# Expert layer of a two-layer encoder step: token rows moved by indirect transfers, expert weights held as whole slabs

### Which function is being tuned?

```python
def _moe(h, router, wg, wu, wd):
    logits = jnp.einsum('bld,de->ble', h, router).astype(jnp.float32)
    top_v, top_i = lax.top_k(logits, TOP_K)              # 2 of 8
    gates = jax.nn.softmax(top_v, axis=-1)
    dense_gate = jnp.sum(jax.nn.one_hot(top_i, N_EXPERTS) * gates[..., None], axis=-2)
    out = jnp.zeros_like(h)
    for e in range(N_EXPERTS):                           # silu(h wg) * (h wu), then wd
        out = out + dense_gate[..., e:e + 1] * _swiglu(h, wg[e], wu[e], wd[e])
    return out
# in the layer: h = rms(x) * (1 + sc2) + sh2;  x = x + g2 * _moe(h, ...)
```

### What was edited?

- **Weights.** The ring has seven slots of a whole slab, 128 x 12 KB (1.5 MB). One transfer fills one slab; it waits until the down part of the slab seven places before has been split. A unit is now read across two slabs, in one instruction where they lie side by side and in two where the ring wraps (pairs 3 and 10 of an item).
- **Tokens in.** The normed tokens are copied once, unsplit, and stored as rows in HBM (`h_rows`). From `pick`, TensorE makes four columns per slot (gate, token row, prompt row, sample row); VectorE turns them into row numbers, out of range where a slot has none; POOL fetches the rows of an item with one indirect transfer into `gtok`. `pick` is plain float32 now.
- **Tokens out.** x is transposed to rows and stored into the output before the experts; g2 is spread over the partitions (`g2row`). An item's output is scaled by the slots' gates on the way out of PSUM (`gate_rows`), multiplied by g2 of either group (`gate_features`, in steps 2 and 3 of the next item), and added to the output rows in HBM by two indirect transfers that add (`add_rows`). `acc`, `scatter`, `y_rest`, and the final transposes and copies go.

```diff
@@ SP @@
+            def expert(i, e):
+                for s in range(NFX):
+                    if not isinstance(i, int) or s >= RAW:
+                        sp.wait_ge(sem("u_lo_done"), unit(i, (s - RAW) // 2 + 1, 2, 1))
+                    r = raw_at(s)
+                    slab = e * NFX + s
+                    src = w_moe[slab] if isinstance(slab, int) else w_moe[bass.ds(slab, 1)].rearrange("a p n -> p (a n)")
+                    sp.dma_start(xring[:, r * SLABW:(r + 1) * SLABW], src).then_inc(raw_full[r], 16)
@@ helpers @@
+        def raw_parts(p, c):
+            first, c0 = (2 * p, D * c) if c < 2 else (2 * (p - 1) % NFX, 2 * D)
+            a, b = raw_at(first) * SLABW, raw_at(first + 1) * SLABW
+            if b == a + SLABW:
+                return [(slice(0, UNITW), tiles(xring[:, a:a + 2 * SLABW], 2)[:, :, c0:c0 + D])]
+            return [(slice(0, D), xring[:, a + c0:a + c0 + D]), (slice(D, UNITW), xring[:, b + c0:b + c0 + D])]
@@ TensorE @@
+                if l == DEPTH - 1:                      # after modulation(("n2", l)), before h2_ready
+                    for g, (t0, n) in enumerate(TB):
+                        for f in range(2):
+                            o = use(("xt", g, f))
+                            for k in range(4):
+                                last = nc.tensor.transpose(o[0:n, 128 * k:128 * k + 128],
+                                                           xT[:, (4 * f + k) * T + t0:(4 * f + k) * T + t0 + n], ident)
+                            full(last, ("xt", g, f))
...
 def slots(i):
-                for g, (t0, n) in enumerate(TB):
-                    nc.tensor.transpose(banks[6][:, t0:t0 + n], pick[0:n, g, :].bitcast(F32), ident[0:n, 0:n])
-                    last = mm(banks[7][:, 0:1], pick[0:n, g, :].bitcast(F32), gatei[0:n, g, bass.ds(nth(i, 1), 1)],
+                    last = mm(banks[6][:, 0:4], pick[0:n, g, :], slot_cols[0:n, g, bass.ds(nth(i, 1), 1), :],
                               start=g == 0, stop=g == 2)
@@ TensorE, item @@
-                    if 2 <= p < 6 and not first:
-                        scatter(after(i, -1), range(2 * p - 4, 2 * p - 2))
-                    if p == 7:
-                        slots(i)
-                    if p in (9, 10) and more:
-                        gather(after(i, 1), p - 9)
+                    if p == 6 and more:
+                        slots(after(i, 1))
                     if p in (11, 12) and more:
                         turn_tokens(after(i, 1), p - 11)
@@ ScalarE @@
+            def gate_rows(i):                           # where round_y was
+                act.wait_ge(sem("u_used"), nth(i, UNITS, UNITS + 3))
+                act.wait_ge(sem("slot_set"), nth(i, 1, 1))
+                act.wait_ge(sem("x_stored"), 48)
+                for u in range(2):
+                    A(y_tok[:, 512 * u:512 * u + 512], banks[4 + u][:, :], ACT.Copy, scale=slot_gate[:, 0:1]
+                      ).then_inc(sem("y_read"), 1)
@@ VectorE @@
+            def set_slots(i):
+                if not (isinstance(i, int) and i == 0):
+                    dve.wait_ge(sem("rows_added"), nth(i, 32))
+                dve.wait_ge(sem("slot_rows_ready"), nth(i, 1, 1))
+                v.tensor_copy(row_to[:, :], slot_next[:, 1:3])
+                v.tensor_copy(slot_gate[:, :], slot_next[:, 0:1]).then_inc(sem("slot_set"), 1)
+            def gate_features(i, g):
+                for u in range(2):
+                    dve.wait_ge(sem("y_read"), nth(i, 2, u + 1))
+                    part = slice(512 * u, 512 * u + 512)
+                    v.tensor_tensor(y_add[:, g, part], y_tok[:, part], g2row[:, g, part], ALU.mult
+                                    ).then_inc(sem("rows_gated"), 1)
@@ VectorE, item @@
-                    if p == 1 and not first:
-                        y_rest(after(i, -1))
-                    if 3 <= p < 7 and not first:
-                        add_scattered(after(i, -1), range(2 * p - 6, 2 * p - 4))
+                    if p in (2, 3) and not first:
+                        gate_features(after(i, -1), p - 2)
+                    if p == 5:
+                        if more:
+                            choose(after(i, 1))
+                        if not first:
+                            set_slots(i)
+                    if p == 7 and more:
+                        slot_rows(after(i, 1))
@@ GpSimd @@
+            def fetch_tokens(i):
+                pool.wait_ge(sem("slot_rows_ready"), nth(i, 1, 1))
+                if not (isinstance(i, int) and i == 0):
+                    pool.wait_ge(sem("tokens_turned"), nth(i, 2))
+                pool.indirect_dma_start(gtok, None, h_rows, bass.IndirectOffsetOnAxis(row_from[:, 0:1], 0),
+                                        bounds_check=T - 1, oob_is_err=False).then_inc(sem("tokens_fetched"), 16)
+            def add_rows(i):
+                for g, last in ((0, SEQ - 1), (1, DEC - 1)):
+                    pool.wait_ge(sem("rows_gated"), nth(i, 4, 2 * g + 2))
+                    pool.indirect_dma_start(y_out[g], bass.IndirectOffsetOnAxis(row_to[:, g:g + 1], 0), y_add[:, g], None,
+                                            bounds_check=last, oob_is_err=False, compute_op=ALU.add
+                                            ).then_inc(sem("rows_added"), 16)
+                pool.wait_ge(sem("rows_added"), nth(i, 32, 32))
+            fetch_tokens(0)
+            pool.wait_ge(sem("x_stored"), 48)
+            fetch_tokens(1)
+            with pool.Fori(0, middle) as i:
+                add_rows((i, 0))
+                fetch_tokens((i, 2))
+            add_rows((middle, 0))
+            add_rows((middle, 1))
```

More of the change, by code:

```diff
@@ L43 @@
 ITEMS = 12
+FAR = 1024
 GRP = ((0, 0, SEQ), (1, SEQ, DEC))
@@ L258, in psum_plan @@
         else:
+            for g in range(3):
+                for f in range(2):
+                    use(("xt", g, f))
+            for g in range(2):
+                for f in range(2):
+                    use(("g2", g, f))
             use(("logits",))
@@ L892, in _ @@
                 modulation(("n2", l))
+                if l == DEPTH - 1:
+                    for g, (t0, n) in enumerate(TB):
+                        for f in range(2):
+                            o = use(("xt", g, f))
[3 more added lines that the diff above has]
+                            full(last, ("xt", g, f))
+                    for g in range(2):
+                        for f in range(2):
+                            o = use(("g2", g, f))
+                            for k in range(4):
+                                last = nc.tensor.transpose(o[:, 128 * k:128 * k + 128],
+                                                           mods[l][:, 40 + 4 * f + k, g:g + 1].to_broadcast([128, 128]),
+                                                           ident)
+                            full(last, ("g2", g, f))
                 pe.wait_ge(sem("h2_ready"), l + 1)
@@ L1082, in _ @@
             down(final, PAIRS - 1, split_at(0, 2))
-            scatter(final)
-            for f in range(2):
-                pe.wait_ge(sem("y_final"), 4 * f + 4)
-                for g, (t0, n) in enumerate(TB):
-                    o = use(("y", g, f))
-                    for k in range(4):
-                        last = nc.tensor.transpose(o[0:n, 128 * k:128 * k + 128],
-                                                   xT[:, (4 * f + k) * T + t0:(4 * f + k) * T + t0 + n], ident)
-                    full(last, ("y", g, f))
         @block.scalar
@@ L1387, in item @@
                         round_unit(after(i, 1), 0, 0)
-                    if p == 8:
-                        slots(i)
-                    if p in (10, 11) and more:
-                        gather_out(after(i, 1), p - 10)
             act.wait_ge(sem("state_out"), 32 * DEPTH)
@@ L1398, in _ @@
             middle = act.value_load(ids[0:1, ITEMS:ITEMS + 1], min_val=NX - 2, max_val=ITEMS - 2)
-            for half in range(2):
-                gather_out(0, half)
             for b in range(2):
@@ L2060, in item @@
                         unit_rest(after(i, 1), 0, 0)
-                    if 3 <= p < 7 and not first:
-                        add_scattered(after(i, -1), range(2 * p - 6, 2 * p - 4))
-                    if first and p == 4:
-                        take(dve, ("ht", 2, 1))
-                        v.memset(acc[:, :, :], 0.0).then_inc(sem("acc_cleared"), 1)
-                        dve.wait_ge(sem("acc_cleared"), 1)
-                    if p == 8 and more:
-                        dve.wait_ge(sem("slots_turned"), nth(i, 1, 1))
-                        choose(after(i, 1))
-                    if p >= 8 and p < 12 and not more:
-                        for k in range(2 * p - 16, 2 * p - 14):
-                            gated_to_x(k, acc[:, k])
+                    if p in (2, 3) and not first:
[7 more added lines that the diff above has]
+                        slot_rows(after(i, 1))
             choose(0)
```

(4 more changed lines are left out.)

231 lines of the change are left out of this document (95 added, 136 removed).

### What does the profiler show before the change?

The page is one execution under the profiler, slowest core; times in us unless marked ns, Lnnn a source line. Parts: engine busy times, 40 slices in busy tenths (PEclk is TensorE's granted clock), DMA queues, the critical chain, the costliest instruction groups (busy, mean ns, idle before and its releaser), DMA issues.

```text
span 1841.8 us, 26983 instructions
## 1 busy us (share of the span) xinstructions
PE 1727.2 (94%) x9690; PEld 1431.8 (78%) x9690; DVE 1306.6 (71%) x1561; ACT 1048.2 (57%) x1162; POOL 17.2 (1%) x31
## 2 busy tenths in 40 slices
PE   5898988999989988789999999999999999999996
PEld 2797576999969856667888788788888887887885
DVE  2576355454466735578888888888988988888894
ACT  2362433444345433357777777776767777777672
POOL 0000100000000010000000000000000000000000
PEclk9899998999999999779999999999999999999997
DMA  9562355445445312369999999999999999999981
GB/s 355 209 250 81 140 183 225 161 159 187 165 175 204 120 49 98 137 226 367 327 357 351 330 363 349 334 357 335 356 355 332 352 352 329 355 362 329 363 320 49
DMA packets 107754, 480.97 MB, mean 261 GB/s; under 512 B 7712, under 2 KB 7872, under 8 KB 95264
## 3 DMA queue, kind: packets, MB, share of 16 engines
q1 hardware_dynamic: 106128, 475.69, 70.8%
q0 software_dynamic: 1552, 4.28, 0.7%
HBM read 476.97 MB, written 2.97 MB: 261 GB/s over the span
## 4 chain that ended last, share of the span: by engine, by line
PE 86%; DVE 7%; issue 3%; ACT 2%; DMA 1%; DVEq 0%; SPq 0%; POOL 0%; ACTq 0%; POOLq 0%
PE bank L996 16%; PE bank L976 11%; PE bank L978 10%; PE bank L977 10%; PE bank L594 7%; PE bank L596 7%; PE bank L595 7%; PE bank L630 2%; PE bank L602 1%; PE bank L986 1%; PE bank L744 1%; PE bank L609 1%; PE bank L805 1%; ACT u_hi L1329 1%; PE bank L1033 1%
## 5 line engine op out<-in xcount | busy, mean ns | idle before, releaser
L1997 DVE TENSOR_TENSOR u_lo<-xring,u_hi 128x2048 fp32r<-128x2048 f32 x335 | 763.0, 2289 | 110.9 <-ACT u_hi L1329 106.2
L1329 ACT ACTIVATE u_hi<-xring 128x2048 fp32r<-128x2048 f32 x335 | 640.4, 1914 | 52.8 <-PE bank L996 48.6
L976 PE MATMUL bank<-u_hi,hg_hi 128*128 128x512 f32 x896 | 365.3, 408 | 3.4 <-DVE u_lo L1997 2.8
L978 PE MATMUL bank<-u_hi,hg_lo 128*128 128x512 f32 x896 | 352.2, 393 | 0.0
L977 PE MATMUL bank<-u_lo,hg_hi 128*128 128x512 f32 x896 | 350.8, 392 | 0.0
L976 PEld LDWEIGHTS bank<-u_hi,hg_hi 128*128 128x128 f32 x896 | 168.9, 188 | 42.5 <-issue 9.2
L978 PEld LDWEIGHTS bank<-u_hi,hg_lo 128*128 128x128 f32 x896 | 168.7, 188 | 37.4
L977 PEld LDWEIGHTS bank<-u_lo,hg_hi 128*128 128x128 f32 x896 | 169.4, 189 | 30.4
L594 PE MATMUL bank<-hm_hi,wm_hi 128*128 128x288 f32 x480 | 147.7, 308 | 30.7 <-DVE hm_lo L1459 27.4
L996 PE MATMUL bank<-u_hi,at_hi 128*128 128x512 f32 x448 | 139.5, 393 | 6.7 <-DVE at_lo L2016 6.7
L595 PE MATMUL bank<-hm_hi,wm_lo 128*128 128x288 f32 x480 | 144.2, 300 | 0.0
(11 more groups left out here) (315 smaller groups left out, 2454.6 us busy)
## 6 DMA issues: line engine op xcount, KB each, us to landing
xring<-w_moe SPq DMA_DIRECT2D x336, 1024.0 KB, 5.6
ring<-w_ada SPq DMA_DIRECT2D x32, 1536.0 KB, 6.7
ring<-w_win SPq DMA_DIRECT2D x22, 1024.0 KB, 6.6
ring<-w_up SPq DMA_DIRECT2D x22, 1024.0 KB, 4.9
ring<-w_down SPq DMA_DIRECT2D x8, 1408.0 KB, 6.0
ring<-w_wo SPq DMA_DIRECT2D x8, 1024.0 KB, 4.7
ring<-w_wqb SPq DMA_DIRECT2D x2, 1152.0 KB, 5.8
ring<-w_wkvb SPq DMA_DIRECT2D x2, 1024.0 KB, 4.8
```

The lines of the kernel that those rows point to most:

```text
L976: mm(banks[p % 2][:, :], hg_hi[:, k], w_hi, start=k == 0, stop=False)
L978: last = mm(banks[p % 2][:, :], hg_lo[:, k], w_hi, start=False, stop=k == KD - 1)
L1329: A(u_hi[:, split_at(p, c)], xring[:, r * UNITW:(r + 1) * UNITW], ACT.Copy).then_inc(sem("u_hi_done"), counts)
L1997: v.tensor_tensor(u_lo[:, s], xring[:, r * UNITW:(r + 1) * UNITW], u_hi[:, s].bitcast(F32), ALU.subtract).then_inc(sem("u_lo_done"), counts)
```

### What were the times without the change?

| what | value |
|---|---|
| three runs, us | 1840.73, 1842.61, 1848.92 (median 1842.61) |
| profiled execution, us | 1843.64, its span 1841.8 |
| busy: PE, DVE, ACT | 1727.2 us (94%), 1306.6 (71%), 1048.2 (57%) |
| read from HBM, written | 476.97 MB, 2.97 MB |
| weight transfers of the experts | 336 of 1024 KB, 5.6 us from issue to landing (median) |
| chain that ended last | PE 86%, DVE 7%, issue 3%, ACT 2%, DMA 1% |

### What happened to the run time?

New time over old: 0.984, so faster.

The changed kernel takes 1814.05 us in the median (1811.74 to 1817.60, four runs) against 1842.53 for the kernel before on the same chip: a ratio of 0.984, 95% interval 0.981 to 0.987. By that interval it is faster, by 28 us (1.6%) where 53 were forecast; the time lies in the range of 1772 to 1822, 24 us above the 1790 of the forecast. The profiled execution took 1816.29 us with a span of 1814.5, so 27.4 us less than the span before.

A forecast was written before the change was run, and what follows sets the result against it. TensorE was taken as the bound, transfers close behind. Stage 41.7, end 11.5 and head 0 sum to 53 us saved, from 1843.6 to 1790 us; range 1772 to 1822.

The forecast's parts named there:

- the lateness of the slabs: Expert stage: whole slabs lead by 7.1 us, POOL's transfers use up the cover at times; 1.0 us an item lost, 0 to 4.
- bare steps: Expert item: steps with only a pair's three weight units, 8.42 or 8.41 us, expected to stay 8.4.
- what leaves TensorE: Middle item: scatter and gather (2.86 + 3.56) and 0.61 of the slot columns go, 7.03 us of TensorE time.
- VectorE: Steps 2 and 3 of an item: two products each, 1.28 us a pair; 0.4 us an item lost, between 0 and 1.2.
- rival 2: Expert stage: slab lead too short; landing of 9.5 us gives steps of 9.3, items of 132.4, total 1875; chance 0.06.
- the forecast's own sign: Trace after: bare steps above 8.6 us with the engines' share below 1.0 would mean the slab lead is too short.
- the whole of 2.86: First five steps of an item: 2.86 us for four scatter steps and a wait for y's split, all expected to go.
- The last item: Last of eight expert items: no gather, so 4.3 us less 1.4 of losses, 2.9 us gained.
- The end: After the last product: 21.5 us become 10, 11.5 saved; between 2 and 15 by the second sum's landing.
- The head: Before the first expert product: new transposes fit a 9.60 us wait; 0 taken, between 3 us gained and 5 lost.
- Rival 1: Expert stage: transfers become the bound, items 122.6 or 126.3 us, total 1803 or 1828; chances 0.13 and 0.05.
- Rival 3: Slot change in step 5: sums landing past 17 us hold VectorE; at 25 us the total is 1846; chance 0.05.

The follow-up runs named there:

- two rings: Changed kernel with each slab's gate/up and down parts in separate rings, gate/up released early: 1792.81 us, ratio 0.971 to the kernel before.
- experiment 7: ScalarE's copy behind rounding, gating products one a step, slot change later: on separate gate/up and down rings 1783.51 us; on the earlier 4 KB-row units 1786.86.
- experiment 4: Changed kernel without the adding transfers and, from the second item on, without the token fetch; whole slabs stay: 1783.84 us in one run.
- experiment 5: Changed kernel without the token fetch from the second item on; the adding transfers stand: 1818.88 us in one run.
- experiment 3: Changed kernel without the two adding indirect transfers of each item; the token fetch stands: 1794.48 us in one run.

### Why was the prediction right and wrong?

The time fell into the range because the largest miss, the lateness of the slabs, stayed within the bounds given for it; the forecast itself was 24 us too good, and a range of 50 us about a gain of 53 forgives much. Of the signs that it named, bare steps of 8.4 between disturbances, no products of scatter and gather, a share of 0.92 and waits that go back to a slab came. Middle items of 120 to 122 us (124.16), over 360 GB/s (356) and an end of 10 us (14.2) did not.

**Right: what leaves TensorE.** 7.03 us an item were worked out; the floor, 127.01 - 119.87 = 7.14, shows it. Undisturbed bare steps are still 8.40. The first item lost 5.09 for a forecast of 5.2. The slot step keeps 0.88 for 0.85.

**Right in kind, a little too small: VectorE.** The forecast took 0.4 us an item; steps 3 and 4 with two rings keep 0.45 and 0.09, and experiment 7 takes both away: 0.54.

**Wrong: the lateness of the slabs, 1.0 us an item.** The lead (7.1, for 7.2 in the median of experiment 4) and the undisturbed landing (6.25 there, for 6.4 to 6.6 in the earlier trace rows) were about right. That POOL's transfers would use the cover up "at times" was sized by guess; it happens in every middle item, in three to five steps of each, and costs 3.13 (124.16 less 121.03), within the 0 to 4 that were given. Six items by 2.13 are 12.8 of the 17.5 us that the stage lacks. The forecast looked at one slab against one lead; but the slab is requested while the second of the pair before may still be moving, so a pair delayed by a sum delays the next. This is the mechanism of rival 2, in doses; as a steady state, which rival 2 priced, it didn't come, since steps between disturbances go back to 8.40. By the forecast's own sign (bare steps above 8.6, share below 1.0) step 9 of four of the six middle items, 8.73 to 9.83 us, belongs to it.

**Wrong: the whole of 2.86 counted as scatter and its wait.** 0.64 of it comes back in step 1, by ScalarE's copy of the rows, which stands where the rounding of y stood: 6 x 0.64 = 3.8 us. An edit that replaces work in a queue leaves its wait if the new work holds the same place. With 12.8, 0.8 of VectorE and 1.0 of the first and last items, less 0.7 that TensorE lost beyond the 7.03, this makes 17.7 of the 17.5.

**The last item** lost 2.0 for a forecast of 2.9; without lateness and with both orders mended it is 4.6.

**The end: 7.3 us gained for 11.5.** From the last product to the end of the span pass 14.2 us (1800.3 to 1814.5), where 21.5 became 10 in the forecast. After the last product, beside the earlier trace rows:

```profile
1800.44 1.26 ACT L1356 ACTIVATE x_rows<-bank,slot_gate 128x512 f32<-128x512 f32 x2 [8.05 <-PE bank L1022]
1801.22 2.50 DVE L2024 TENSOR_TENSOR x_rows<-x_rows,g2row 128x512 f32<-128x512 f32 x4 [6.45 <-ACT x_rows L1356]
1803.38 1.76 POOL L2126 DMA_INDIRECT y_prompt<-x_rows,row_to  x1 [91.64 <-DVE x_rows L2024]
1805.44 1.54 POOL L2126 DMA_INDIRECT y_sample<-x_rows,row_to  x1 [0.30 <-issue]
```

Reads and gating end 3.4 us after the last matrix product (1800.3 to 1803.72), for 3.3 worked out. POOL issues the two sums one after the other, which the forecast left out: the second begins 1.7 us after the gating. It lands 4.1 later, sooner than the 6 taken, at 1809.6; the span ends at 1814.5. The forecast's 10 had nothing for those 4.9 after the last landing, which were 2.7 before (1839.2 to 1841.8). Most of them is one closing instruction of POOL's queue, in the kernel before and in the kernel after (ns):

```profile
L275 POOLq DRAIN  x1: 2269/2269/2269, 1839.3 to 1839.3; - x1
```

```profile
L283 POOLq DRAIN  x1: 4481/4481/4481, 1809.8 to 1809.8; - x1
```

It takes 4.48 us in the kernel after, 3.91 in experiment 5, 3.17 in experiment 3 and 2.60 in experiment 4, whose launches issue 24, 17, 8 and 1 indirect transfers: some 0.08 us for each, though all but the last two had landed long before. By the Trainium skill, "DMA: Bandwidth & Descriptors", Anatomy of one DMA, the estimate was 3.2 for half a megabyte. The two sums took 4.6 and 4.1 for 0.16 MB together, for which the same rule would give an estimate of 2.4 at most; so the rule was too short, as the 6 was too long.

**The head: 4.3 us lost for 0.** The router's products begin 3.15 us later (767.70 against 764.55), after layers that the change leaves as they are. In the eleven traces of this case they begin anywhere from 761.46 to 773.35, so these 3.15 can't be put down to the change. From them to the first expert product it is now 35.68 instead of 33.62, and 35.67 to 37.89 in all ten changed kernels. The first pass gives 0.9 of the two back before its transposes (11.78 us for 12.66):

```profile
767.70 7.95 PE L964 MATMUL bank<-router,hT 128*128 128x8 f32 x48 [5.01 <-DVE hT L1469]
...
792.42 1.53 PE L1032 MATMUL bank<-slot_cols,pick 128*128 128x4 f32 x6 [10.06 <-DVE pick L1970]
...
795.33 2.37 POOL L2118 DMA_INDIRECT hT<-h_rows,row_from  x1 [10.69 <-issue]
800.80 1.97 PE L1041 MATMUL bank<-cst,hT 128*128 128x128 f32 x8 [6.85 <-DMA hT<-h_rows,row_from]
```

The transposes fit into the gap (9.60 before, 5.01 left). Slots to first product took 11.0, in the 7.4 to 11.9 that were given.

**The rivals.** Rival 1 did not come: the share is 0.92, and experiment 7 moves 374 GB/s over an item. The Trainium skill's 358 for one core ("DMA: Bandwidth & Descriptors", Specifications) lies under that; the page has it as 716 GB/s of a memory stack over two cores, and here one core runs. The measurement decides. Rival 3 did not come: the sums land in 8.0 us (prompt) and 14.6 (sample) in the median of the stage, under the 17 that the slot change allows, and VectorE never waits for them there; in the last item the sum lands at 1721.4, 0.8 us ahead of the slot change.

### What carries over to other kernels?

Compare a transfer's lead with its landing in the company it will have: a lead that covers a quiet landing by one microsecond is paid for as soon as another queue adds traffic, and a late transfer delays the next one. A larger transfer unit also ties the release of its early part to the use of its last part; split the buffer where the uses are a step apart. When work in an in-order queue is replaced, ask what stands behind the new work, as of the old.

### What did the runs show of the hardware that was not expected?

- Rows of 4 KB carried 372 GB/s over a whole item with the engines' share at 1.00, rows of 8 and 4 KB 374 at 0.97; the width was worth three hundredths of the engines' time, not a limit.
- POOL's closing DRAIN grew with the number of indirect transfers of the launch, by some 0.08 us each (2.60 us with 1, 4.48 with 24).
- POOL's issue of the second sum took 1.54 us in the quiet end and 5.36 in the stage (1085.09 to 1090.45), and its landing 4.1 against 14.6. VectorE was busy without a gap until 1089.35 in that stretch. The Trainium skill, "SBUF — State Buffer", SBUF: two separate sides, says that POOL can't write a transfer's descriptors while VectorE runs an instruction in a mode that takes a port that both use, such as a float32 copy. VectorE's work here is products and subtractions of two operands, and the runs don't show such a lock: the first sum's issue (2.01 us at 1076.58) ends inside a subtraction, and so does the second's in experiment 7 with two rings (3.09 us, 1081.79 to 1084.88, VectorE busy to 1085.99). What makes it 5.36 is open.
- A small VectorE instruction of the router that takes 0.18 us before took 1.75 in the kernel after, beside POOL's issues and its clearing of the token buffer:

```profile
782.92 1.75 DVE L1927 TENSOR_SCALAR rt<-rt 128x24 f32<-128x24 f32 x1
783.17 0.50 POOL L2107 DMA_DIRECT2D y_sample<-x_rows  x1
783.67 0.97 POOL L2110 MEMSET hT<- 128x1024 f32 x1
```

It ends with the clearing (784.67 and 784.64), and is 1.75 to 1.76 us long in all ten changed kernels. That would be 1.6 of the 2.06 us that the head lost behind the router; no run here moved the clearing, so it isn't shown.
